# Nine low parts made by ScalarE and an adding transfer instead of by VectorE

### What is the reference?

```python
def second_block(x, mem, ...):
    h = rmsnorm_2(x, norm_mix[l])
    proj = h @ w_in[l]                      # (256 x 1024) @ (1024 x 7176)
    fq, fk, fv, ff, su, hq, hf, hi, hg, gl = jnp.split(proj, split_pts, axis=-1)
    y_fox = fox_attention(q, k, v, log_f)   # causal attention with a forget gate
    y_s5 = s5_mixer(su, ...)                # a complex linear recurrence over time
    y_hg = hgrn2_mixer(hq, hf, hi, hg, ...) # a gated linear recurrence
    ...
```

### What was edited?

For nine chunks of "in2" (numbers 14 to 22 of its own), VectorE's subtraction is left out. ScalarE, behind the high part, writes the negative of the high part over the chunk in its ring slot. GpSimd then starts a transfer that reads the chunk from HBM again and adds it to what lies in the slot. That makes the low part. ScalarE turns to the high part of such a chunk half a chunk earlier in its order than before. TensorE waits for the transfer's semaphore where it waited for VectorE's. GpSimd's transfers stand behind its S5 phases in its program, and at most two are under way.

```diff
@@ -38,6 +38,7 @@
 ARENA = 23936 + 2048
 ADA = 7
 RING = 7
+ADDED = range(14, 23)
 EPS = 1e-6
 NEG = -1e30
 NH = 16
@@ -439,6 +440,9 @@
         self.split_no = []
         self.split_chunk = []
         self.narrow_splits = set()
+        self.added = []
+        self.negative_in = self.sem("negative_in")
+        self.low_added = [self.sem(f"low_added{i}") for i in range(2)]
         self.ps = ctx.enter_context(nc.psum_tensor("ps", [P, 8, 512], F32))
         self.where_p, self.where_c = where_p, where_c
         self.sems, self.raised = {}, {}
@@ -453,6 +457,13 @@
         self.stage_done = self.sem("stage_done")
         self.params_in, self.mem_in, self.ident_in = self.sem("params_in"), self.sem("mem_in"), self.sem("ident_in")
         self.x_in, self.inputs_in = self.sem("x_in"), self.sem("inputs_in")
+
+    def low_in(self, s):
+
+        if s in self.added:
+            n = self.added.index(s)
+            return self.low_added[n % 2], 16 * (n // 2 + 1)
+        return self.lo_done, s + 1 - sum(a < s for a in self.added)
 
     def sem(self, name):
         return self.ctx.enter_context(self.nc.semaphore(name))
@@ -1022,7 +1033,7 @@
                     pe.wait_ge(k.act_took, k.act_groups[g - 1])
                 pe.wait_ge(k.dve_took, k.dve_groups[g - 1])
             pe.wait_ge(k.hi_done, s + 1)
-            pe.wait_ge(k.lo_done, s + 1)
+            pe.wait_ge(*k.low_in(s))
             k0, nk = chunks_of(self.kt)[j]
             for kk in range(nk):
                 f = k0 + kk
@@ -1146,7 +1157,7 @@
             if e >= 1:
                 self.take_on_act(act, st, e - 1)
             for q in range(CK):
-                if q == 2:
+                if q == (0 if self.first_own + e + 2 in k.added else 2):
                     split_hi(k, act, self.first_own + e + 3)
                 yield
         split_hi(k, act, self.first_own + len(self.own) + 2)
@@ -1299,6 +1310,10 @@
             act.wait_ge(k.chunk_used, s - HI + 1)
         n = 2 if s in k.narrow_splits else CK
         act.activation(k.w_hi[:, s % HI, 0:n, :], k.ring[:, c % RING, 0:n, :], ACT.Identity).then_inc(k.hi_done, 1)
+        if s in k.added:
+            act.wait_ge(k.hi_done, s + 1)
+            act.activation(k.w_lo[:, c % RING, :, :], k.w_hi[:, s % HI, :, :].bitcast(F32), ACT.Identity, scale=-1.0) \
+               .then_inc(k.negative_in, 1)
 
 
 def split_lo(k, dve, upto):
@@ -1307,6 +1322,8 @@
         s = k.split["dve"]
         c = k.split_chunk[s]
         k.split["dve"] += 1
+        if s in k.added:
+            continue
         dve.wait_ge(k.hi_done, s + 1)
         n = 2 if s in k.narrow_splits else CK
         dve.tensor_tensor(k.w_lo[:, c % RING, 0:n, :], k.ring[:, c % RING, 0:n, :],
@@ -3125,6 +3142,16 @@
         act.activation(self.z, self.z, ACT.Gelu_apprx_tanh).then_inc(m["s5_gelu"].sem, 1)
         yield
 
+    def add_lows(self, pool):
+
+        k = self.k
+        for n, s in enumerate(k.added):
+            c = k.split_chunk[s]
+            pool.wait_ge(k.negative_in, n + 1)
+            if n >= 2:
+                pool.wait_ge(k.low_added[n % 2], 16 * (n // 2))
+            pool.dma_start(k.w_lo[:, c % RING, :, :], k.stream[c], accum_op=ALU.add).then_inc(k.low_added[n % 2], 16)
+
     def gpsimd(self, pool, st):
         k, m = self.k, self.m
 
@@ -3143,6 +3170,7 @@
 
         for i in range(S5T):
             phases(i)
+        self.add_lows(pool)
 
     def vector(self, dve, st):
         k, m = self.k, self.m
@@ -3653,7 +3681,9 @@
     outs = by_ranges((1, to_features(suT)), (1, to_features(fT)), (1, (q_act, q_dve)), (1, to_rows(hi)),
                      (2, to_rows(fqk)), (1, to_rows(fv)), (1, (hg_act, hg_dve)),
                      *((2, to_rows(gl[:, :, n * D:(n + 1) * D])) for n in (2, 1, 0)))
-    return Product(k, "in2", Operand(None, k.h_hi, k.h_lo, join.made), *outs, act_after, None, lead=(join,))
+    in2 = Product(k, "in2", Operand(None, k.h_hi, k.h_lo, join.made), *outs, act_after, None, lead=(join,))
+    k.added = [in2.first_own + e for e in ADDED]
+    return in2
 
 
 class Gates(Stage):
@@ -4465,6 +4495,7 @@
 def program(nc, x, stream, params, consts, mem, masks, bias, cond, out, where_p, where_c):
     with ExitStack() as ctx:
         k = Core(nc, ctx, params.shape[1], consts.shape[1], where_p, where_c)
+        k.stream = stream
         kept = nc.dram_tensor("kept", (2, P, TT, D), F32).ap()
         kept_hi = nc.dram_tensor("kept_hi", (P, KD, TOK), F32).ap()
         k.mem_dram = mem[0].rearrange("(t p) d -> p t d", p=P)
```

### What did one profiled run look like?

The page is one execution under the profiler, slowest core; times in us unless marked ns, Lnnn a source line. Parts: engine busy times, 40 slices in busy tenths (PEclk is TensorE's granted clock), DMA queues, the critical chain, the costliest instruction groups (busy, mean ns, idle before and its releaser), DMA issues.

```text
span 1583.5 us, 22355 instructions
## 1 busy us (share of the span) xinstructions
PE 1477.0 (93%) x8910; PEld 1268.9 (80%) x8910; DVE 1142.7 (72%) x1824; ACT 791.2 (50%) x1079; POOL 83.7 (5%) x82
## 2 busy tenths in 40 slices
PE   4879998999999999999999999889999899899998
PEld 3878875789988888877899888756786578789987
DVE  6698765599876857766786567999985675566653
ACT  3646654454533636454555435556555634353442
POOL 0000000000000000000000002940020000000000
PEclk8889999999999999999999999999999999999999
DMA  9855623468778543335566555333334243245551
GB/s 384 351 222 207 240 87 120 153 231 358 288 289 339 201 181 133 133 133 213 194 231 240 183 217 191 129 107 108 132 133 160 83 156 133 83 162 187 188 195 65
DMA packets 42518, 298.57 MB, mean 189 GB/s; under 512 B 4656, under 2 KB 4912, under 8 KB 7472
## 3 DMA queue, kind: packets, MB, share of 16 engines
q1 hardware_dynamic: 39984, 283.52, 48.4%
q0 software_dynamic: 1568, 8.39, 1.4%
q10 hardware_dynamic: 864, 5.24, 0.9%
HBM read 292.94 MB, written 4.19 MB: 188 GB/s over the span
## 4 chain that ended last, share of the span: by engine, by line
PE 46%; DVE 21%; PEld 15%; issue 8%; ACT 7%; DMA 2%; PEldq 1%; SPq 0%; ACTq 0%; DVEq 0%
PE ps L1036 19%; PE ps L1044 15%; PEld ps L1036 8%; DVE ring_at_lo L1312 6%; PEld ps L1044 6%; ACT w_hi L1301 3%; DMA ring_at<-stream 2%; DVE ring_at L1173 2%; PE ps L1077 2%; PE ps L2618 1%; DVE arena_at L2184 1%; DVE arena_at L3185 1%; PE ps L3529 1%; DVE arena_at L3194 1%; PE ps L3088 1%
## 5 line engine op out<-in xcount | busy, mean ns | idle before, releaser
L1312 DVE TENSOR_TENSOR ring_at_lo<-ring_at,w_hi 128x2048 fp32r<-128x2048 f32 (+1 forms) x218 | 496.3, 2279 | 172.3 <-ACT w_hi L1301 171.9
L1301 ACT ACTIVATE w_hi<-ring_at 128x2048 fp32r<-128x2048 f32 (+1 forms) x218 | 412.3, 1898 | 183.3 <-PE ps L1036 120.9
L1036 PE MATMUL ps<-w_hi,arena_at_lo 128*128 128x512 f32 x1104 | 300.6, 394 | 1.6 <-DVEq L4479 0.8
L1044 PE MATMUL ps<-h_hi,w_hi 128*128 128x256 f32 x1440 | 240.4, 289 | 17.3 <-DVE ring_at_lo L1312 9.6
L1036 PEld LDWEIGHTS ps<-w_hi,arena_at_lo 128*128 128x128 f32 x1104 | 204.3, 188 | 46.1 <-issue 2.7
L1044 PE MATMUL ps<-hT_at_lo,w_hi 128*128 128x256 f32 x1440 | 230.9, 282 | 0.0
L1044 PE MATMUL ps<-h_hi,ring_at_lo 128*128 128x256 f32 x1440 | 230.6, 282 | 0.0
L1044 PEld LDWEIGHTS ps<-h_hi,w_hi 128*128 128x128 f32 x1440 | 201.0, 192 | 25.7 <-issue 19.0
L1044 PEld LDWEIGHTS ps<-hT_at_lo,w_hi 128*128 128x128 f32 x1440 | 197.9, 191 | 0.0
L1044 PEld LDWEIGHTS ps<-h_hi,ring_at_lo 128*128 128x128 f32 x1440 | 197.9, 191 | 0.0
L1036 PE MATMUL ps<-ring_at_lo,arena_at_lo 128*128 128x512 f32 x552 | 170.4, 390 | 0.0
(11 more groups left out here) (464 smaller groups left out, 1654.0 us busy)
## 6 DMA issues: line engine op xcount, KB each, us to landing
ring_at<-stream SPq DMA_DIRECT2D x266, 1024.0 KB, 4.9
arena_at_lo<-kept_hi POOLq DMA_DIRECT2D x4, 1024.0 KB, 7.2
arena_at<-bias ACTq DMA_DIRECT2D x4, 768.0 KB, 7.0
kept<-arena_at POOLq DMA_DIRECT2D x4, 512.0 KB, 4.3
arena_at<-kept ACTq DMA_DIRECT2D x2, 1024.0 KB, 5.8
x_res<-x SPq DMA_DIRECT2D x1, 1024.0 KB, 11.4
arena_at<-mem POOLq DMA_DIRECT2D x1, 1024.0 KB, 12.6
kept_hi<-arena_at_lo POOLq DMA_DIRECT2D x1, 1024.0 KB, 10.5
```

What stands on the lines that cost most here:

```text
L1036: mm = pe.matmul(k.ps[:, bank + t, :], x_tile(f, slice(t * P, (t + 1) * P)), w, start=first and n == 0, stop=last and n == 2)
L1044: mm = pe.matmul(k.ps[:, bank + q // 2, (q % 2) * TOK:(q % 2 + 1) * TOK], w[:, q * P:(q + 1) * P], x, start=first and n == 0 and q % 2 == ...
L1301: act.activation(k.w_hi[:, s % HI, 0:n, :], k.ring[:, c % RING, 0:n, :], ACT.Identity).then_inc(k.hi_done, 1)
L1312: dve.tensor_tensor(k.w_lo[:, c % RING, 0:n, :], k.ring[:, c % RING, 0:n, :], k.w_hi[:, s % HI, 0:n, :].bitcast(F32), ALU.subtract).then_i ...
```

### What were the times without the change?

| what | value |
|---|---|
| time, median of 3 executions | 1585.3 us (1582.95 to 1586.74) |
| the profiled execution: its own time | 1585.28 us |
| the profiled execution: span in the profile | 1583.5 us |
| TensorE (PE) busy | 1477.0 us, 93% |
| VectorE (DVE) busy | 1142.7 us, 72% |
| ScalarE (ACT) busy | 791.2 us, 50% |
| GpSimd (POOL) busy | 83.7 us, 5% |
| chain that ended last | PE 46%, DVE 21%, PEld 15%, issue 8%, ACT 7%, DMA 2% |

### What was expected?

VectorE was taken to set the pace from about 1060 to 1125 us, with TensorE next. About 7 us gained less 2 us given back made 5 us net: 1580 us, range 1573 to 1589.

### Faster or slower?

The edit cost 1.2% of the run time.

The kernel after takes 1603.36 us (median of 4 executions, 1599.64 to 1605.5) against 1584.34 us for the kernel before on the same chip: 1.0115 times, 95% interval 1.0085 to 1.0145. By the ratio it is 18 us slower; the medians lie 19.0 us apart. The profiled execution has a span of 1601.2 us.

What follows compares the result with a forecast made beforehand.

Steps and rivals of the forecast that it cites:

- VectorE sets the pace, and relieving it brings about 7 us: Where the nine chunks are prepared, about 1060 to 1125 us, VectorE was the limit; dropping nine subtractions gains about 7 us.
- The 6 us of idle TensorE that capped the gain: From 1060 to 1148 us TensorE, next limit, had 6.0 us idle, so not all of VectorE's 20.5 us could return.
- 2 us given back to ScalarE and late transfers: Of the gain, 2 us lost to ScalarE, with tables and evictions in the same order, and to single late transfers.
- The transfer takes 8 to 10 us and is mostly hidden: GpSimd's adding transfer: 8 to 10 us, 12 to 14 with copy and negation, begun two chunks ahead, hidden for most chunks.
- The lead itself: Two chunks ahead of a low part's use: at least 11.8 us, 14 to 16 with the S5 matmuls between.
- The strongest way to the other side: transfers of 16 us or more: At the nine chunks, three high buffers give 8.6 us cycles, about 1 us more each; ends near 1593 us; slower 0.24.

### Why was the prediction wrong?

The forecast was 1580 us, a gain of 5 us; measured were 1603.36 us against 1584.34 us. Chunks are numbered as those of the second block's input product; the nine that the change treats are 14 to 22. Where a time at a chunk is given, it is from one profiled execution of each kernel, counted from the start of chunk 11, ahead of the change.

**The main cause.** The change put ScalarE's work for a chunk half a chunk earlier in its fixed order and doubled it, from 1.9 to 3.8 us, ahead of the exponentials on which the gated recurrence waits. Two things hold the exponentials back. A high part can only be written when TensorE has finished the chunk three before; with the early order alone ScalarE waited 13.3 us for this, in four places, where it waited 5.3 us in one. And the passes themselves stand in the way: with small transfers 7.6 us of them stood ahead of the table load of the exponentials, where 1.9 us stood. VectorE then lacks the exponentials and TensorE VectorE's operands (waits of 8.63 and 6.87 us there), and a late TensorE makes ScalarE's next wait longer (7.09 us in the kernel after, where TensorE was late through a stall for a transfer). With transfers shrunk from 1 MB to 64 KB, so that TensorE waited for none, the kernel took 1.0088 times the kernel before in this early order (interval 1.0059 to 1.0117) and 0.9985 times in the old order (0.9968 to 1.0001). With the 1 MB transfers the old order alone brought 1.0115 times down to 1.0036: 0.8%, 12.5 us of the 18 us. At the start of chunk 23 the two profiled executions lie 12.7 us apart, 12.4 us of it arising from chunk 18 on, where the gated recurrence is woven in: that stretch took 52.0 us before, 62.6 with full and 63.1 with small transfers in the early order, and 50.2 and 53.0 in the old one.

**"VectorE sets the pace, and relieving it brings about 7 us".** The first step that failed. With the nine subtractions left out and nothing in their place the kernel ran 0.9978 times as long (interval 0.9962 to 0.9994), a gain of 3.5 us, not 7 (5.3 us between the medians). The window it was read from, 1076 to 1084 us with VectorE full and TensorE at 5.12 us, lies, but for its last 0.66 us, ahead of the first subtraction that the change removes; the kernel before makes that one here:

```profile
...
1083.34 2.29 DVE L1312 TENSOR_TENSOR ring_at_lo<-ring_at,w_hi 128x2048 fp32r<-128x2048 f32 x1
...
```

After the change that window was the same as before, with TensorE at 5.13 us. From there to 1118 us TensorE's matmuls run chunk behind chunk in the kernel before: without the subtractions VectorE fell to 3.43 us busy of 8 while TensorE stayed at 8.00, and chunks 14 to 18 began at the same times. The 6 us of idle TensorE that capped the gain was a fair cap, over a stretch that was not all within reach: 2.88 of the 6 us lay in that one window.

**"2 us given back to ScalarE and late transfers".** The step that turned the sign. ScalarE was busy for 50.84 of 88.00 us, which seemed to leave room for 17 us more. What counted was the order: what stands behind each new instruction, and what that instruction has to wait for. In the old order the negations cost little (0.9985 against 0.9978 with none, within the intervals). In the early order, the order alone cost 0.46% with no new work, and the order with a second pass of the same length 0.88%. With small transfers in the early order the first exponentials of the gated recurrence came 3.7 us later than before.

**"The transfer takes 8 to 10 us and is mostly hidden".** The size was right: 10.1 us in the median, 8.0 to 14.2. Hidden it was not wholly. In the early order TensorE waited for one transfer, 5.9 us, at chunk 17, whose high part ScalarE made late (1103.8 us against 1100.0 us before), behind the preparation of the gated recurrence:

```profile
...
1103.83 1.91 ACT L1312 ACTIVATE w_hi<-ring_at 128x2048 fp32r<-128x2048 f32 x1
...
```

From the start of that high part to the landing at 1119.2 us it took 15.4 us, against 12 to 14 in the forecast, and it began 9.1 us ahead of the point at which TensorE reaches chunk 17 in the kernel before, both counted from chunk 11, and not two chunks ahead. The lead itself was taken too long as well: the forecast gave two chunks 14 to 16 us, and before the change the two chunks ahead of chunk 18 took 11.2 us, those ahead of chunk 17 13.2 us. Full transfers took 1.0115 times against 1.0088 with small ones, a difference that the intervals do not separate, while the two profiled executions lie 9.5 us apart at chunk 23. How much of the loss in the early order is the transfers' stays open between 4 us (the ratios) and 9.5 us (the two executions; 7.5 us between the medians). In the old order the intervals do separate the two: 1.0036 against 0.9985, 8 us for the transfers. In the profiled executions the full transfers had put TensorE back by 8 us at chunk 18 in either order, 8.3 us in the early and 8.0 us in the old one, since the early order brought other transfers forward but not that of chunk 17. So it saved nothing of the transfers' cost that these traces show, and paid for it elsewhere.

**"The strongest way to the other side: transfers of 16 us or more".** The wrong rival. No transfer took that long. The time came out 10 us above the 1593 us that this way gave. Its sum, 8.6 us a chunk and 1 us more than now, also takes a chunk of about 7.6 us for the kernel before, which no row shows: from the start of chunk 14 to that of chunk 23 the kernel before took 79.0 us, 8.8 us each, more than the cycle of 8.6 us that was to slow them down.

In the old order the terms are -0.22% for the relief, +0.07% for the negations, +0.51% for the transfers, and the early order adds +0.79%: together the measured +1.15%. They add up by construction, being steps from one kernel to the next, and their sizes hang on the order of the steps: with small transfers the early order adds 1.03%. Each ratio behind these terms has an interval of plus or minus 0.16 to 0.30%, and they come from separate sets of runs. That the 10.6 us which the kernel after loses from chunk 18 on are the early order's is shown by the kernels in the old order, which do not lose them; how they divide between the waits and the passes was read from the chain and the waits, and not isolated chunk by chunk.

### What carries over to other kernels?

Before an instruction is moved forward on an engine that works in a fixed order, ask what it waits for and who waits for what stands behind it. A free half of an engine says nothing about that. Read the limit of a stretch at the very instructions that the change removes: a saturated window just ahead of them is no gain. Where earlier issue is meant to hide a transfer, time the new order by itself, without the transfer but with the work that moves along with it; it may cost more than the transfer does.

### What did the runs show of the hardware?

An adding transfer costs about twice a plain one. In the page, part 3 (packets, MB, share of 16 engines), the software queue's packets took 1.4% of 16 engines' span in the kernel before and 4.4% after, so the nine of 1 MB took 70.5 - 22.2 = 48.3 us of all 16 engines, 5.4 us each; SyncE's plain loads took 47.6% for 266 chunks and small things, 762 / 266 = 2.9 us each.

```profile
q1 hardware_dynamic: 39984, 283.52, 47.6%
q0 software_dynamic: 2864, 17.83, 4.4%
```

```profile
q0 software_dynamic: 1568, 8.39, 1.4%
```

The last line is of the kernel before. The plain transfers of the same software queue give the same factor: 22.2 us for 8.39 MB, 2.6 us per MB, against 48.3 us for the 9.44 MB added, 5.1 us per MB.

The Trainium skill, "Collectives: The Full Stack", section "The bandwidth ceiling: the fold count and why AG ≠ RS ≠ AR", says of the adding primitive of collectives that it is slow because it reads two sources, not because of the addition. The trace fits that for a transfer that adds onto on-chip memory, 5.4 against 2.9 us, 1.9 times; it does not tell the second read from the addition.

Most of an adding transfer's latency went with its size: 64 KB landed after 2.7 us in the median, 1 MB after 7.9 us at best.

A stall of TensorE cost more than its length here. After it had stood still for 5.93 us, the granted clock was 0.57 of 2.4 GHz in the mean from 1116 to 1124 us, most of it at the lower level of 1.2 GHz, and the chunk behind it, number 17, 24 matmuls, took 7.66 us where the kernel before took 5.6 us between the starts of chunks 17 and 18.
